# RWKV-7 recursion in a decoder step: sample rows requested and awaited by token, last state product read ahead of nine sample operations

### What does this kernel compute?

```python
def step(S, inp):
    r_t, w_t, k_t, v_t, kk_t, a_t = inp
    sa = jnp.einsum('bhvk,bhk->bhv', S, -kk_t)
    S = S * w_t[:, :, None, :] + sa[..., None] * (kk_t * a_t)[:, :, None, :] + v_t[..., None] * k_t[:, :, None, :]
    return S, jnp.einsum('bhvk,bhk->bhv', S, r_t)
...
S_T, y = lax.scan(step, wkv0.astype(f32), seq)
```

### What was edited?

The 24 row DMAs are issued token by token instead of row kind by row kind, and count on one semaphore per token; VectorE waits before the first operation of each token (every 36 operations) for that token's six DMAs. ScalarE waits for all four tokens, at the place where it waited for all before. The sample output tile `y_sample` is allocated ahead of the stage before, so that it no longer lies on the rows that the DMAs read. In the last group (`m` = 3) six sample operations instead of seven follow the masks of each level, and the nine that are left run behind `read_state(3)`.

```diff
-    W.y, W.ys = outer.sb("y", [P, 2, D]), outer.sb("y_sample", [P, DS, HD])
+    W.y = outer.sb("y", [P, 2, D])
...
                     if n == 0:
                         dve.wait_ge(st_in, 16)
-                        dve.wait_ge(W.spread, 16 * 6 * DS)
+                    if n % (2 * 2 * 9) == 0:
+                        dve.wait_ge(W.spread[t], 16 * 6)
...
+                done = 0
                 for m in range(4):
                     for l in range(1, 6):
...
-                        for n in range(PER_LEVEL):
-                            sample(PER_LEVEL * (5 * m + l - 1) + n)
+                        for n in range(PER_LEVEL if m < 3 else PER_LEVEL - 1):
+                            sample(done)
+                            done += 1
...
-                for n in range(20 * PER_LEVEL, SAMPLE_OPS):
+                read_state(3)
+                for n in range(done, SAMPLE_OPS):
                     sample(n)
-                read_state(3)
...
                     if m == 0:
-                        act.wait_ge(W.spread, 16 * 6 * DS)
+                        for t in range(DS):
+                            act.wait_ge(W.spread[t], 16 * 6)
...
-                for i in range(6):
-                    for t in range(DS):
+                for t in range(DS):
+                    for i in range(6):
                         sp.dma_start(W.sv[:, i, t, :], W.rows[t:NS:DS, i, :].rearrange("b (h d) -> b h d", d=HD)) \
-                            .then_inc(W.spread, 16)
+                            .then_inc(W.spread[t], 16)
...
-                    W.spread, W.st_out = r.sem("samples_spread"), r.sem("state_out")
+                    W.spread, W.st_out = [r.sem(f"samples_spread{t}") for t in range(DS)], r.sem("state_out")
...
+                        W.ys = r.sb("y_sample", [P, DS, HD])
                         stage_derive(nc, G, R, W)
```

### What does the profiler show before the change?

How to read it: one execution, slowest core, us unless ns; L and a number is a source line. 1 busy time by engine, 2 the same in 40 slices (tenths; PEclk the granted TensorE clock), 3 DMA queues, 4 the chain that set the end, 5 groups by cost and what they waited for, 6 DMA issues and landing times. The chain is left out here.

```text
span 2340.9 us, 32946 instructions
## 1 busy us (share of the span) xinstructions
PE 1990.1 (85%) x13120; PEld 1609.3 (69%) x13121; DVE 1478.0 (63%) x2090; ACT 1084.4 (46%) x1672; POOL 75.6 (3%) x114
## 2 busy tenths in 40 slices
PE   6985566656999788998987788679999999999997
PEld 4663566645999665555675566568888888888885
DVE  5116699853443215675218664268999999999995
ACT  3102222212433115776126453157777777777773
POOL 4000000000000000000110000000000000000000
PEclk8996778868999898998857799779999999999999
DMA  5100100034443546530103386579999999999992
GB/s 206 68 5 0 51 2 2 2 115 144 145 164 142 194 154 205 215 145 13 37 7 138 118 360 172 165 257 342 366 362 364 367 362 366 364 363 367 363 361 85
DMA packets 291233, 448.20 MB, mean 191 GB/s; under 512 B 41881, under 2 KB 254089, under 8 KB 288627
## 3 DMA queue, kind: packets, MB, share of 16 engines
q1 hardware_dynamic: 287324, 374.61, 47.6%
q0 software_dynamic: 3456, 71.30, 7.4%
q10 hardware_dynamic: 294, 0.11, 0.0%
HBM read 438.53 MB, written 14.85 MB: 194 GB/s over the span
## 5 line engine op out<-in xcount | busy, mean ns | idle before, releaser
L2882 DVE TENSOR_TENSOR moe.w_gate_up_lo<-mw.raw,moe.w_gate_up_hi 128x2048 fp32r<-128x2048 f32 x176 | 402.7, 2289 | 71.8 <-ACT moe.w_gate_up_hi L2823 71.4
L2823 ACT CAST moe.w_gate_up_hi<-mw.raw 128x2048 fp32r<-128x2048 f32 x176 | 337.8, 1920 | 103.5 <-PE moe.b L1130 99.1
L1128 PE MATMUL moe.b<-moe.w_gate_up_hi,moe.x_block_hi 128*128 128x512 f32 x704 | 278.5, 396 | 1.4 <-DVE moe.x_block_lo L2882 1.4
L1130 PE MATMUL moe.b<-moe.w_gate_up_hi,moe.x_block_lo 128*128 128x512 f32 x704 | 276.3, 392 | 0.0
L1129 PE MATMUL moe.b<-moe.w_gate_up_lo,moe.x_block_hi 128*128 128x512 f32 x704 | 276.0, 392 | 0.0
L2882 DVE TENSOR_TENSOR moe.w_down_lo<-mw.raw,moe.w_down_hi 128x2048 fp32r<-128x2048 f32 x88 | 201.3, 2288 | 13.7 <-ACT moe.w_down_hi L2829 12.8
L2829 ACT CAST moe.w_down_hi<-mw.raw 128x2048 fp32r<-128x2048 f32 x88 | 168.5, 1915 | 49.7 <-PE moe.b L1130 48.4
L1552 DVE COPY cmp.rows_t<-cmp.b 64x256 f32<-64x256 f32 (+1 forms) x288 | 114.1, 396 | 69.2 <-PE cmp.b L1517 65.8
L1130 PEld LDWEIGHTS moe.b<-moe.w_gate_up_hi,moe.x_block_lo 128*128 128x128 f32 x704 | 133.2, 189 | 28.5
L1128 PEld LDWEIGHTS moe.b<-moe.w_gate_up_hi,moe.x_block_hi 128*128 128x128 f32 x704 | 133.2, 189 | 28.3 <-DVE moe.x_block_lo L2882 1.8
L1129 PEld LDWEIGHTS moe.b<-moe.w_gate_up_lo,moe.x_block_hi 128*128 128x128 f32 x704 | 133.3, 189 | 26.4
(11 more groups left out here) (590 smaller groups left out, 3756.5 us busy)
## 6 DMA issues: line engine op xcount, KB each, us to landing
mw.raw<-in_moe_w_gate SPq DMA_DIRECT2D x176, 512.0 KB, 6.1
mw.raw<-in_moe_w_up SPq DMA_DIRECT2D x176, 512.0 KB, 8.0
mw.raw<-in_moe_w_down SPq DMA_DIRECT2D x176, 512.0 KB, 6.8
rin.w_rkv<-in_rw_w_rkv SPq DMA_DIRECT2D x3, 4096.0 KB, 16.9
ffn.w<-in_ffn_w_gate SPq DMA_DIRECT2D x11, 1024.0 KB, 5.2
ffn.w<-in_ffn_w_up SPq DMA_DIRECT2D x11, 1024.0 KB, 7.6
ffn.w<-in_ffn_w_down SPq DMA_DIRECT2D x10, 1024.0 KB, 5.9
out_win_kv_sample<-in_state_win_kv SPq DMA_DIRECT2D x1, 8128.0 KB
```

Source lines behind the costliest of these rows:

```text
L1128: nc.tensor.matmul(out, w_hi, x_hi, start=start, stop=False)
L1130: return nc.tensor.matmul(out, w_lo, x_hi, start=False, stop=stop)
L2823: nc.scalar.copy(wgu_hi[:, h % 3], raw_gu(t, x)).then_inc(gu_high, 1)
L2882: return nc.vector.tensor_tensor(out, x, high, ALU.subtract)
```

### How long did it take before?

| what | value |
|---|---|
| time, median of 3 runs | 2334.32 us (2333.66 to 2337.92) |
| the profiled execution's own time | 2342.71 us |
| its span in the profile | 2340.9 us |
| TensorE busy over the span | 85% |
| VectorE busy over the span | 63% |
| ScalarE busy over the span | 46% |
| recursion stage, from its first DMA issue to that of the next stage | 241.59 to 488.35 us |

### Faster or slower?

The kernel now needs 0.65% less time.

| what | before | after |
|---|---|---|
| time, median of 6 runs | 2336.24 us (2333.66 to 2342.19) | 2323.24 us (2312.74 to 2325.10) |
| ratio, 95% interval | | 0.9935 [0.9918, 0.9952] |
| the profiled execution's own time | 2342.71 us | 2312.74 us |
| its span | 2340.9 us | 2310.9 us |
| recursion stage in the trace, from the issue of the state load to that of the next stage's weights | 246.75 us | 229.55 us |

The ratio stands for 11 to 19 us less.

A forecast was written before the change was run, and what follows sets the result against it. VectorE was taken to set the pace in the recursion; savings of 7.4 us at its start and 9.6 us at its end, both on the one path, sum to 17.0 us, giving 2317.3 us, range 2313 to 2324.

The forecast's parts named there:

- The mechanism: Recursion stage: VectorE sets the pace, every inverse level waits for its masks, so VectorE idle time is handed on.
- the two terms of the sum: Recursion stage, two VectorE idle stretches: 7.4 us saved at the first sample operation, 9.6 us at the last state read.
- The start, forecast 7.4 us: First sample operation: token 0's six requests land at 251 to 252.5 us, before VectorE's wait at 252.97; saves 7.4 us.
- The end, forecast 9.6 us: Last state read to state step: nine operations, 10.2 us, cover 9.77 us of idle; state step starts 9.6 us earlier.
- the way to end slower: Matmul stages behind: earlier, denser work shifts TensorE's granted clock, they lose over 17 us, about 2341 us; slower 0.03.

The follow-up runs named there:

- second series: The kernel after, unchanged, run again against the kernel before: 2316.28 us against 2336.58, ratio 0.9906 [0.9884, 0.9928].

### Why was the prediction right?

The main cause of the measured gain is that two idle times of VectorE were filled in a stage where VectorE sets the pace: 7.6 us at its start, when it waited for all 24 transfers of sample rows, and 9.5 us at its end, when it waited for the products behind the last state read. In the traces the recursion stage fell from 246.75 us to 229.55 and, in a second execution, to 229.46 us: 17.2 us, where 17.0 were forecast. The times, 2336.24 to 2323.24 us (ratio 0.9935 [0.9918, 0.9952]) and in a second series 2336.58 to 2316.28 us (0.9906 [0.9884, 0.9928]), agree with 17.2 us, which is a ratio of 0.9926.

The whole time was forecast as 2317.3 us, range 2313 to 2324. The first median, 2323.24 us, lies near the upper end of that range, and single runs of the same kernel took from 2312.25 to 2325.10 us. The mechanism and the two terms of the sum were right; that the first median fell inside the range is in part luck (points 5 and 6).

1. *The start, forecast 7.4 us.* The forecast had six requests issued and landed just before VectorE needs them. In the trace the first sample operation starts 11.37 us behind the issue of the state load instead of 18.99, with no idle: 7.6 us. The rows came earlier than the forecast's 251 to 252.5 us: by 250 us 855 small packets had moved, and six requests are 768, which gives some 3 us of slack (an estimate that takes the packets in the order of the requests). That they queue behind the state load is borne out: SyncE issued them from 242.03 us, and none moved before 248 us, when 2.06 MB, the state load, were through. With this part alone the stage took 239.35 us, 7.40 less, and the kernel a ratio of 0.996 [0.9944, 0.9977].

2. *What makes that gain.* With one semaphore per token but the requests in the old order, the first sample operation came 17.13 us behind the state load, only 1.9 us earlier than before: the sixth row of token 0 is then the 21st of 24 requests, each of which holds SyncE 0.72 us (17.20 over 24). So with separate semaphores the order of the requests makes the remaining 5.8 us. That the order needs them is read from the code and not measured: one wait for all 24 requests ends with the last of them, whatever their order. The Trainium skill, "DMA: Bandwidth & Descriptors", section "Why a DMA increments its semaphore by 16 and not by 1", adds that with two transfers in flight on one shared semaphore, a wait for the first one's count can pass before its data has landed, because early completions of the later one fill the count; by that, waiting for the first six of a shared count would not be safe. No run here shows that.

3. *The end, forecast 9.6 us.* The forecast had nine operations of 1.13 us cover an idle time of 9.77 us, with the read not held up by its product and the chain of products on TensorE and ScalarE behind the read ending at nearly the same time. In the trace the product ended at 444.27, 6.65 us after the masks where 6.2 were forecast, and the read began at 445.08; from the read to the state step it took 10.86 us, all of it VectorE work. The last copy of the products ended 10.27 us behind the read (455.35 us), as in the kernel before (472.85 less 462.58). The gain beside the 7.6 us is 9.5 us. With the end alone the stage took 237.44 us, 9.31 less. With the read moved ahead of only the four operations that stood last, 5.25 us of idle remained and the stage took 242.10 us, 4.65 less: an operation behind the read is worth its 1.13 us as long as idle time is left there.

4. *That nothing takes it back in the stage.* In a stretch of 45 us in the middle of the recursion VectorE was as full as before (44.97 us), and its idle at the turn from the third to the fourth group of heads went from 6.33 to 6.50 us. The two parts measured alone, 7.40 and 9.31 us, add up to within 0.5 us of both together.

5. *The clock, forecast as the way to end slower, and the stages behind.* The forecast let the stages behind keep their length and start earlier. In the traces they did not keep it. The two profiled executions differ by 30.0 us in their spans, of which the recursion stage has 17.2; the other 12.8 us lie behind it, in stages whose instructions the change doesn't touch. One of them is the compression of the cached rows, which TensorE fills; a stretch of it before, after, and in the second execution of the kernel after (stretch, length, busy time and number of instructions of PE, which is TensorE's matmuls, PEld, its weight loads, DVE, which is VectorE, ACT, which is ScalarE, and POOL, then granted clock, DMA share and GB/s):

```profile
876.05:1055.02 178.97, 159.70 (x736) 100.44 (x737) 117.84 (x265) 120.22 (x287) 6.55 (x7) 0.94 0.50 186
```

```profile
853.97:1028.16 174.19, 155.33 (x736) 96.82 (x737) 117.78 (x265) 120.22 (x287) 6.56 (x7) 0.96 0.51 192
```

```profile
853.26:1027.63 174.37, 155.32 (x736) 96.83 (x737) 117.78 (x265) 120.41 (x288) 6.55 (x7) 0.96 0.51 191
```

VectorE and ScalarE are busy as long as before, TensorE is not: the granted clock was 0.96 instead of 0.94, and the stretch 4.6 to 4.8 us shorter. From the end of the recursion stage to the end of this stretch the kernel before took 566.67 us, the two executions of the kernel after 557.01 and 557.27 us: 9.4 to 9.7 us less, both times. Behind it they took 1282.74 and 1292.67 us, against 1285.88. So the first difference came with the kernel, as far as two executions against one can tell, and the second differs between executions. Whether the earlier start makes the first, by the clock, or the one traced execution of the kernel before was long there, is open; the kernel with separate semaphores and the old order, whose recursion stage was longer than before, took 556.66 and 556.59 us there. What is shown for the change is thus the 17.2 us inside the stage. That the whole times agree with it is no proof that nothing is gained or lost behind it; one series came out at 13.0 us and the other at 20.3.

6. *What the forecast took for granted.* The 10.51 us from the last state read to the state step were counted as fixed. They hold at the clock that this stretch has in the kernel before (0.81) and after (0.84). With the row requests in the old order under separate semaphores the same stretch ran at 0.50, took 14.49 us in both traces, and the stage ended 249.08 and 249.24 us after its start, later than before, though its sample operations had begun 1.9 us earlier. What about that kernel lowers the clock there is not shown. The forecast was right there by the clock that this kernel happened to keep; none of the rows it was made from shows the clock of that stretch.

### What carries over to other kernels?

Where an engine is full for a whole stage, look at its idle time at the two ends, which was worth nearly its full length here (7.40 of 7.6 us and 9.31 of 9.5 us, each filled alone): look there for a wait that asks for more than the first piece of work needs, and for work of other engines that could start before the last independent operations. When a queue issues many small transfers, put those that the first consumer needs first, and give that group its own semaphore; the semaphore without the order gained 1.9 us of 7.6. Count a closing run of matmuls at both levels of the granted clock before trusting a gain of a few microseconds: the one here took 10.51 us at 0.81 and 14.49 us at 0.50.

### What did the runs show of the hardware?

Where two executions of one kernel were traced, the granted clock of the closing stretch, from the last state read to the state step, was the same in both. It was 0.84 in the two traces of the kernel after and 0.50 in the two of the kernel with one semaphore per token but the requests in the old order (stretch, length, busy time of TensorE's matmuls, of its weight loads, of VectorE, ScalarE and GpSimd, then granted clock, DMA share and GB/s):

```profile
445.08:455.94 10.86, 10.11 (x137) 9.68 (x138) 10.86 (x12) 3.51 (x9) 0.00 (x0) 0.84 0.01 2
444.30:455.20 10.90, 10.15 (x138) 9.73 (x139) 10.90 (x13) 3.52 (x9) 0.00 (x0) 0.84 0.01 2
```

Where the stage lay in the span does not explain it: with the old order it began at 239.26 and 240.19 us, and a kernel that only reads the last state product ahead of four operations began it between these, at 239.84 us, and had 0.84. In the kernel before, TensorE was idle ahead of that stretch from 455.62 to 463.04 us. The clock fell to 0.50, the 1.2 GHz level, during that idle time, stayed there for the first products and came back to 1.00, the 2.4 GHz level, while they ran (stretches of 2 us):

```profile
457.34:459.34 2.00, 0.00 (x0) 0.00 (x0) 2.00 (x3) 0.00 (x0) 0.00 (x0) 1.00 0.00 0
459.34:461.34 2.00, 0.00 (x0) 0.00 (x0) 2.00 (x2) 0.00 (x0) 0.00 (x0) 0.58 0.00 0
...
463.34:465.34 2.00, 2.00 (x44) 2.00 (x41) 0.00 (x0) 0.00 (x0) 0.00 (x0) 0.50 0.00 0
465.34:467.34 2.00, 2.00 (x32) 1.93 (x31) 0.00 (x0) 0.58 (x1) 0.00 (x0) 0.72 0.04 8
467.34:469.34 2.00, 1.93 (x18) 1.73 (x17) 0.00 (x0) 1.46 (x4) 0.00 (x0) 1.00 0.00 0
```

In the kernel with the requests in the old order the engine was idle for a shorter time, 451.65 to 457.93 us, the clock fell in the same way, and it did not come back although the engine ran the same products:

```profile
454.23:456.23 2.00, 0.00 (x0) 0.00 (x0) 2.00 (x2) 0.00 (x0) 0.00 (x0) 0.50 0.00 0
...
458.23:460.23 2.00, 2.00 (x43) 2.00 (x41) 0.00 (x0) 0.00 (x0) 0.00 (x0) 0.50 0.00 0
...
466.23:468.23 2.00, 2.00 (x15) 2.00 (x14) 0.00 (x0) 0.00 (x0) 0.00 (x0) 0.50 0.00 0
```

What makes the difference is left open; no run here varied it by itself. The Trainium skill, "TensorE: Matmul & The Clock Gate", section "What's actually happening", states the same two levels and says that recent activity releases the higher one. The rows of the kernel before agree where the clock rises; the rows with the old order do not, since TensorE was busy 2.00 of 2.00 us in each of the stretches from 458.23 to 482.23 us and the clock stayed at 0.50. The page also says that the moment of the change differs from run to run. In this stage the two kernels with two traces each do not show that: the stage repeated to 0.1 and 0.2 us. Far behind it, where the two traces of the kernel after differ by 9.9 us (1282.74 and 1292.67 us), it would fit, but no row here shows it.
